# Filler products on the matmul engine, a shorter threshold search, four earlier weight loads and another split of the last norm

## The diff under test

A helper issues products of a matrix of ones with a constant tile of 320 columns into an otherwise unused psum bank; nobody reads them. It is called with 75 products at the end of the HGRN2 group, 26 in the last projection's stage, 14 before the affinities are turned, 7 in each of the 14 search rounds, 4 behind them, 26 behind the positions and 34 behind the first list. In a search round VectorE now adds up `low` and a base for the next thresholds while the counts are summed, so that the next thresholds follow from the hits in one operation instead of two; every round keeps its own thresholds and results, and the final threshold is the largest one that passed. Four of the seven first weight slots (4, 5, 6, 2) are asked for once the last projection has read its weights, the other three where all seven were; SyncE asks for the search's constants without waiting for the stage to end. In the last norm VectorE multiplies by g and GpSimd adds b (VectorE adds it from row block 11 on), where GpSimd multiplied 13 blocks and VectorE added b to all; ScalarE's roots and normalizations of the last expert are put into other steps.

```diff
+        def keep_clock_pe(pe, bank, n):
+
+            for _ in range(n):
+                pe.matmul(ps[bank][:, 0:320], onesR, zsel_t[:, :], start=True, stop=True)
...
                 square_sum_hg_pe(pe, n)
+            pe.wait_ge(s_oa, 16)
+            keep_clock_pe(pe, 7, 75)
...
                     project_pe(pe, t, w_o, s_wom)
+                if t == 16:
+                    keep_clock_pe(pe, 7, 26)
...
         def rt_sp(sp):
+            sp.wait_ge(s_wom, 16)
             sp.dma_start(out=grp, in_=c_grp).then_inc(s_rtc, 16)
             sp.dma_start(out=Fb(0, 2048), in_=c_iota).then_inc(s_rtc, 16)
...
         def rt_pe(pe):
+            keep_clock_pe(pe, 5, 14)
             pe.wait_ge(s_rv, 5)
             for h in range(2):
                 ins = pe.transpose(ps[3][:, 128 * h:128 * h + 128], aff[:, 128 * h:128 * h + 128], ident)
             ins.then_inc(s_aft, 1)
             pe.wait_ge(s_rtc, 32)
             for it in range(NITER):
-                pe.wait_ge(s_bis, 5 * it + 4)
+                keep_clock_pe(pe, 5, 7)
+                pe.wait_ge(s_bis, 6 * it + 3)
                 pe.wait_ge(s_rex, it + 2)
                 pe.matmul(ps[it % 2][:, 0:3], grp, cnt3, start=True, stop=True).then_inc(s_cnt, 1)
+            keep_clock_pe(pe, 5, 4)
...
             ins.then_inc(s_pos, 1)
+            keep_clock_pe(pe, 5, 26)
...
-                quarter, n = 4.0 ** -(it + 1), 5 * it
+                quarter, n = 4.0 ** -(it + 1), 6 * it
                 total = ps[it % 2][:, 0:3]
-                dve.wait_ge(s_bis, n + 2)
+                dve.wait_ge(s_bis, n + 1)
                 for i in range(2):
-                    dve.tensor_scalar((maskT, under)[i], affT, thr3[:, i:i + 1], 0.0, ALU.is_lt, ALU.add, accum_out=cnt3[:, i:i + 1]).then_inc(s_bis, 1)
+                    dve.tensor_scalar((maskT, under)[i], affT, thr3[it][:, i:i + 1], 0.0, ALU.is_lt, ALU.add, accum_out=cnt3[:, i:i + 1]).then_inc(s_bis, 1)
+                dve.scalar_tensor_tensor(low, hits, 4.0 * quarter, low, ALU.mult, ALU.add).then_inc(s_bis, 1)
+                dve.wait_ge(s_bis, n + 4)
+                dve.scalar_tensor_tensor(base3, step3, quarter / 4, low.broadcast_to([128, 3]), ALU.mult, ALU.add).then_inc(s_bis, 1)
 
                 dve.wait_ge(s_cnt, it + 1)
-                dve.scalar_tensor_tensor(over3, total, 1.0, most3, ALU.mult, ALU.is_le, accum_out=hits).then_inc(s_bis, 1)
-                dve.wait_ge(s_bis, n + 5)
-                dve.scalar_tensor_tensor(low, hits, quarter, low, ALU.mult, ALU.add).then_inc(s_bis, 1)
+                dve.scalar_tensor_tensor(over3[it], total, 1.0, most3, ALU.mult, ALU.is_le, accum_out=hits).then_inc(s_bis, 1)
                 dve.wait_ge(s_bis, n + 6)
-                dve.scalar_tensor_tensor(thr3, step3, quarter / 4, low.broadcast_to([128, 3]), ALU.mult, ALU.add).then_inc(s_bis, 1)
+                if it + 1 < NITER:
+                    dve.scalar_tensor_tensor(thr3[it + 1], hits.broadcast_to([128, 3]), quarter, base3, ALU.mult, ALU.add).then_inc(s_bis, 1)
+
+            dve.tensor_tensor(passed, passed, tested, ALU.mult).then_inc(s_bis, 1)
+            dve.wait_ge(s_bis, 6 * NITER + 1)
+            dve.tensor_reduce(low, passed, axis=AX.X, op=ALU.max).then_inc(s_bis, 1)
+            dve.wait_ge(s_bis, 6 * NITER + 2)
             dve.tensor_scalar(maskT, affT, low, None, ALU.is_ge).then_inc(s_rv, 1)
...
-        def moe_w_pool(pool, f0, f1):
-            for f in range(f0, f1):
-                if f == 248:
-                    for t in range(4):
-                        chosen_rows_pool(pool, t)
...
-                if 251 <= f < 254:
-                    base_gain_pool(pool, f - 251)
...
             list_pe(pe, 0)
+            keep_clock_pe(pe, 5, 34)
...
-            act.wait_ge(s_lnr, R3 + 2 * (b // 8))
-            for t in range(a, b):
+
+        def base_xhat_act(act, *chunks):
+            for t in chunks:
+                act.wait_ge(s_lnr, R3 + 2 * (t // 8) + 2)
                 act.activation(shift3[:, t:t + 1], mean3[:, t:t + 1], AF.Copy, scale=rstd3[:, t:t + 1]).then_inc(s_lnn, 1)
 
-        def base_xhat_act(act, t):
-            act.wait_ge(s_lnn, N3 + t + 1)
-            if t >= NZ:
-                act.wait_ge(s_cr[1 if t < 10 else 2], 64 if t < 10 else 96)
-            act.activation(zb[t], acc[:, t, :], AF.Identity, bias=shift3[:, t:t + 1], scale=rstd3[:, t:t + 1]).then_inc(s_lnx, 1)
...
-        def base_gain_pool(pool, t):
-            if t == 0:
-                pool.wait_ge(s_lnp, 32)
-            pool.wait_ge(s_lnx, X3 + t + 1)
-            pool.tensor_tensor(zb[t], zb[t], gB, ALU.mult).then_inc(s_l3g, 1)
+            for t in chunks:
+                act.wait_ge(s_lnn, N3 + t + 1)
+                if t >= NZ:
+                    act.wait_ge(s_cr[1 if t < 10 else 2], 64 if t < 10 else 96)
+                act.activation(zb[t], acc[:, t, :], AF.Identity, bias=shift3[:, t:t + 1], scale=rstd3[:, t:t + 1]).then_inc(s_lnx, 1)
+
+        def base_bias_pool(pool, t):
+            pool.wait_ge(s_l3g, t + 1)
+            pool.tensor_tensor(zb[t], zb[t], bB, ALU.add).then_inc(s_l3p, 1)
 
         def base_gain_dve(dve, t):
-            if t == NG:
-                dve.wait_ge(s_rows, 4)
-            dve.wait_ge(s_lnx, X3 + t + 1)
-            dve.tensor_tensor(zb[t], zb[t], gP, ALU.mult).then_inc(s_l3w, 1)
-
-        def base_bias_dve(dve, t):
             if t == 0:
                 dve.wait_ge(s_rows, 2)
-            if t < NG:
-                dve.wait_ge(s_l3g, t + 1)
-            else:
-                dve.wait_ge(s_l3w, t - NG + 1)
+            dve.wait_ge(s_lnx, X3 + t + 1)
+            dve.tensor_tensor(zb[t], zb[t], gP, ALU.mult).then_inc(s_l3g, 1)
+
+        def base_bias_dve(dve, t):
+            if t == NPB:
+                dve.wait_ge(s_rows, 4)
+            dve.wait_ge(s_l3g, t + 1)
             dve.tensor_tensor(zb[t], zb[t], bP, ALU.add).then_inc(s_l3b, 1)
 
         def base_dve(dve, fb):
-            if fb == 10:
-                base_bias_dve(dve, 0)
-                base_bias_dve(dve, 1)
-            elif fb == 11:
-                base_bias_dve(dve, 2)
-            elif fb == 12:
-                base_bias_dve(dve, 3)
-                base_bias_dve(dve, 4)
-            elif fb == 13:
-                base_bias_dve(dve, 5)
-            elif fb == 14:
-                base_bias_dve(dve, 6)
-                base_bias_dve(dve, 7)
+            if fb == 8:
+                base_gain_dve(dve, 0)
+                base_gain_dve(dve, 1)
+            elif fb > 8:
+                base_gain_dve(dve, fb - 7)
...
         def base_act(act, fb):
+            if fb == 8:
+                act.wait_ge(s_scv, 480)
+                act.wait_ge(s_lnp, 32)
+                for i in range(2):
+                    act.copy(ps[6 + i], gB[:, i * 512:(i + 1) * 512]).then_inc(s_rows, 1)
             if 1 <= fb <= 8:
                 base_square_act(act, 2 * fb - 2)
                 base_square_act(act, 2 * fb - 1)
@@ -2081,20 +2095,20 @@
                 base_rstd_act(act, 0, 8)
             elif 5 <= fb < 8:
                 base_xhat_act(act, fb - 5)
-            elif fb == 8:
+            elif fb == 9:
                 base_rstd_act(act, 8, 16)
                 base_xhat_act(act, 3)
-                act.wait_ge(s_scv, 480)
-                act.wait_ge(s_lnp, 32)
-                for i in range(2):
-                    act.copy(ps[6 + i], bB[:, i * 512:(i + 1) * 512]).then_inc(s_rows, 1)
-            elif 9 <= fb < 15:
-                base_xhat_act(act, 2 * fb - 14)
-                base_xhat_act(act, 2 * fb - 13)
-            elif fb == 15:
+            elif fb == 10:
+                base_xhat_act(act, 4, 5)
+            elif 10 < fb < 14:
+                base_xhat_act(act, fb - 5)
+            elif fb == 14:
+                base_xhat_act(act, 9, 10)
                 act.wait_ge(s_hid, 256)
                 for i in range(2):
-                    act.copy(ps[4 + i], gB[:, i * 512:(i + 1) * 512]).then_inc(s_rows, 1)
+                    act.copy(ps[4 + i], bB[:, i * 512:(i + 1) * 512]).then_inc(s_rows, 1)
+                base_xhat_act(act, 11, 12)
+                base_xhat_act(act, 13, 14, 15)
...
-            for t in BASE[8:]:
-                if t >= NG:
-                    base_gain_dve(dve, t)
+            base_gain_dve(dve, 9)
+            base_gain_dve(dve, 10)
+            base_gain_dve(dve, 11)
+            for t in range(NPB, 16):
+                if t + 1 < 16:
+                    base_gain_dve(dve, t + 1)
                 base_bias_dve(dve, t)
             for cc in range(2):
-                last_rows_dve(dve, cc)
+                dve.wait_ge(s_lnx, X3 + 16 + cc + 1)
+                dve.tensor_tensor(agt[:, cc, :], agt[:, cc, :], gP, ALU.mult).then_inc(s_l3g, 1)
+            dve.wait_ge(s_l3g, 18)
+            dve.tensor_tensor(agt[:, 1, :], agt[:, 1, :], bP, ALU.add).then_inc(s_l3b, 1)
...
         def last_pool(pool):
-            for t in range(3, NG):
```

(67 more changed lines are left out.)

## The program it belongs to

```python
h = layer_norm(x, emb_ln_g, emb_ln_b)
mix = concat([hgrn2_group(...), diff_attention_group(...)]) @ w_mix_out
h = layer_norm(ALPHA * h + mix, ln1_g, ln1_b)
h = layer_norm(ALPHA * h + memory_cross_attention(h, mem, ...), ln2_g, ln2_b)
aff = softmax(h @ w_router)                      # 2048 tokens x 16 experts
gates, idx = top_k(swapaxes(aff, 1, 2), 256)     # each expert chooses 256 tokens
xs = h[idx]
y = (silu(xs @ w_gate) * (xs @ w_up)) @ w_down * gates   # hidden width 2048
moe = zeros_like(h).at[idx].add(y)
h = layer_norm(ALPHA * h + moe, ln3_g, ln3_b)
```

## Where the time went without the edit

| what | before |
|---|---|
| time, median of 3 runs | 2534.01 us (2529.88 to 2538.3) |
| profiled execution: its time, its span | 2518.88 us, 2517.3 us |
| TensorE busy (products) | 2191.5 us, 87% |
| VectorE, ScalarE, GpSimd busy | 1335.4, 925.3, 481.0 us |
| moved by DMA | 508.06 MB, mean 202 GB/s |

### Its profile

One profiled execution on the slowest core, in us unless ns is written; L12 is line 12 of the kernel. 1 busy time (PEld: TensorE's weight loads), 2 busy tenths in 40 slices (PEclk: granted clock), 3 DMA queues, 4 the chain that ended last, 5 costly groups with the idle time before them and its releaser, 6 DMA issues.

```text
span 2517.3 us, 39458 instructions; the slowest of 8 cores (2505.3 to 2517.3 us)
## 1 busy us (share of the span) xinstructions
PE 2191.5 (87%) x12059; PEld 1774.7 (70%) x12059; DVE 1335.4 (53%) x2496; ACT 925.3 (37%) x1611; POOL 481.0 (19%) x781
## 2 busy tenths in 40 slices
PE   5999999898888899996498898989988998888883
PEld 4755555467776787786487787878877787777773
DVE  5557777848885443465323444534444344444465
ACT  5468777856775454432111111111111111111145
POOL 0000000004442000001022222222222222222246
PEclk9979999999997999996599999999999999999997
DMA  8010001010112232114899999999999999999997
GB/s 244 29 26 13 13 13 42 1 40 27 35 35 76 84 101 85 51 76 143 261 336 337 336 335 336 339 338 338 335 337 340 337 338 334 340 339 337 337 331 275
DMA packets 105842, 508.06 MB, mean 202 GB/s; under 512 B 15573, under 2 KB 16618, under 8 KB 71274
## 3 DMA queue, kind: packets, MB, share of 16 engines
q0 software_dynamic: 90432, 461.78, 57.4%
q1 hardware_dynamic: 15210, 43.76, 5.4%
HBM read 484.51 MB, written 26.21 MB: 203 GB/s over the span
## 4 chain that ended last, share of the span: by engine, by line
PE 64%; DMA 12%; DVE 11%; issue 6%; ACT 5%; POOL 1%; DVEq 1%; PEld 0%; ACTq 0%; PEldq 0%; SPq 0%; POOLq 0%
PE psum L1776 14%; DMA SR<-w_gate_up 9%; PE psum L1803 7%; PE psum L392 6%; PE psum L512 6%; PE psum L1199 5%; PE psum L1789 4%; PE psum L499 4%; DVE acc L1924 4%; PE psum L1745 3%; DMA RB<-w_gate_up 2%; PE psum L483 2%; PE psum L238 2%; PE psum L1761 2%; PE psum L847 1%
## 5 line engine op out<-in xcount | busy, mean ns | idle before, releaser
L1776 PE MATMUL psum<-RB,SR 128*128 128x256 f32 x3264 | 451.4, 293 | 35.3 <-DMA SR<-w_gate_up 33.7
L1776 PEld LDWEIGHTS psum<-RB,SR 128*128 128x128 f32 x3264 | 428.7, 199 | 63.2 <-issue 55.5
L1907 DVE TENSOR_TENSOR RB<-sgt,psum 128x256 fp32r<-128x256 f32 x256 | 107.6, 420 | 624.9 <-ACT sgt L1846 611.3
L1846 ACT ACTIVATE sgt<-psum 128x256 f32<-128x256 f32 x256 | 98.1, 383 | 844.5 <-PE psum L1776 838.2
L1924 DVE TENSOR_TENSOR acc<-acc,psum 128x512 f32<-128x512 f32 x448 | 286.8, 680 | 0.8 <-PE psum L1803 0.6
L1803 PE MATMUL psum<-RB 128*128 128x512 f32 x960 | 273.5, 407 | 14.8 <-DVE RB L1914 10.9
L599 ACT ACTIVATE SR<-psum 128x1024 fp32r<-128x1024 f32 x256 | 257.0, 1026 | 75.7 <-PE psum L499 68.0
L1712 POOL DMA_DIRECT2D SR<-w_down x204 | 108.8, 533 | 704.8 <-PE psum L1789 688.8
L392 PE MATMUL psum<-RA,SR 128*128 128x512 f32 x896 | 229.0, 404 | 3.5 <-DVEq L150 1.8
L1789 PE MATMUL psum<-SR,RB 128*128 128x512 f32 x816 | 221.8, 394 | 7.5 <-DVE RB L1907 6.4
L637 DVE TENSOR_TENSOR zacc<-zacc,SR 128x1024 f32<-128x1024 f32 x160 | 195.9, 1224 | 34.4 <-ACT SR L599 24.3
(11 more groups left out here) (315 smaller groups left out, 3278.0 us busy)
## 6 DMA issues: line engine op xcount, KB each, us to landing
SR<-w_gate_up POOLq DMA_DIRECT2D x204, 1024.0 KB
SR<-w_down POOLq DMA_DIRECT2D x204, 512.0 KB
RB<-w_gate_up POOLq DMA_DIRECT2D x52, 1024.0 KB, 47.0
RB<-w_down POOLq DMA_DIRECT2D x52, 512.0 KB, 47.7
x<-x SPq DMA_DIRECT2D x16, 512.0 KB, 7.1
SR<-w_hg POOLq DMA_DIRECT2D x16, 512.0 KB, 4.0
kvw<-w_kv POOLq DMA_DIRECT2D x16, 512.0 KB, 3.9
h<-wos SPq DMA_DIRECT2D x16, 512.0 KB, 2.6
```

Of the source, the lines that this page charges most:

```text
L1776: ins = pe.matmul(ps[4 + f % 2][:, h * 256:(h + 1) * 256], wgu_b[i][:, h, j, :], xs3[ex % 2][:, j, :], start=j == 0, stop=j == 7)
```

## A guess before measuring

The weight stream was taken to bound the kernel from about 1250 us on. About 23 us before the experts, 2 at the HGRN2 end and 4 in the tail made 29, less 2 for overrunning fillers: 2507 us, range 2498 to 2524.

## Timing with the edit

New time over old: 0.9966, so close to no change.

The kernel after takes 2525.07 us (median of 20 runs) against 2535.2 us for the kernel before (20 runs beside them). The ratio is 0.9966 with a 95% interval of 0.9951 to 0.9982: 8.6 us faster (0.0034 x 2535; 4.6 to 12.4 by the interval), where 27 us were forecast. Some executions of every kernel fall into a slower state, with a lower granted clock on half or all of the cores, and the ratios here compare only the executions outside it, so that they differ a little from the ratio of the medians. The profiled execution spans 2521.0 us on its slowest core, core 1.

A forecast was written before the change was run, and what follows sets the result against it.

The forecast's parts named there:

- Ahead of the experts 23 us: Path to the first expert: search, first list, router's end, positions, transposes, first step and constants wait together save about 23 us.
- the tail: After the last product: 2 us from GpSimd's multiplications leaving the path, 2 us from ScalarE's spread-out roots.
- the HGRN2 end: End of the HGRN2 group: gives back about 2 us of half-clock products.
- the bound: Experts: weight stream at 337 GB/s fills the DMA engines over 1000 us; four earlier slots alone do not shorten it.
- the 1.5 us wait for the search's constants: Before the search: it waited some 1.5 us for its constants, which were to come earlier.
- the clock at the router's end: Router's last products and transposes, about 9 us: halving them at full clock gives 4.5 us.
- positions, gap, list, transposes, first step: Search to first expert step, at full clock: list 3.5 us, positions 1.5, transposes of gathered rows 2, first step's products 2.
- the search: Search rounds: one VectorE operation fewer and a halved count product save 0.55 us x 14 = 7.7 us.
- a ScalarE gain: Counted with the tail: 2 us for ScalarE's spread-out roots.

## Afterwards

### Why the prediction was wrong

The forecast was 2507 us, 27 us under the kernel before; measured were 2525.07, which is 8.6 us under by the ratio. The sign and the frame were right, and six terms of the sum were not. Ahead of the experts 23 us were forecast and 6.8 measured; the 4 us of the tail and the 2 us at the HGRN2 end did not come at all. The two largest misses stand ahead of the search: the search's constants landed later instead of earlier (about 5 us), and TensorE's clock was lost once more before the router's last products (about 4 us).

**The main cause of the gain.** From the last projection to the first expert step it is 92.5 us before and 85.7 after, as a mean over the cores: the threshold search is 6.0 us shorter (34.7 to 28.7), first list to first step 4.1 us shorter (18.6 to 14.5), and the search's constants come 3.4 us later. The experts behind it keep their 1241 us (1241.4 and 1241.0), so the earlier first step is not given back there; with 0.4 us from the experts and 0.9 lost in the tail (32.2 to 33.1) the stretches come to 6.3 us, inside the measured 4.6 to 12.4. With all fillers taken out, the search took 31.0 us: 3.7 of its 6.0 us are the shorter round, 2.3 the clock. The whole path to the first step was then 91.3 us, and the kernel at 1.0009 of the kernel before (0.9981 to 1.0036): the fillers' clock is worth about 5 us of the gain.

**Right: the bound.** The prediction said that the weight stream bounds the experts and that four earlier slots shorten nothing by themselves. With all seven slots asked for late again, first list to first step was 14.8 us against 14.5, on a stream at a DMA share of 1.05.

**Wrong: the 1.5 us wait for the search's constants, "which now come earlier".** They are asked for earlier and land later. Between the request and the landing of the 1 MB row lie 16 us instead of 6.5, since 6 MB of the four early slots are under way. From the turning of the affinities to the first count it took 7.3 us instead of 3.9, where a fall by 1.5 was forecast. Counted from the last projection, the row is asked for 8.6 us earlier and lands 1.3 us later; the first round's seven fillers stand behind the wait for it and put the count off by another 1.8 us. The step that failed is that the prediction looked at the time of the request and not at what else moved onto the DMA engines at that moment, nor at which fillers the wait holds back. Two runs isolate it: with the 64 KB group matrix, which is all that the search needs, on its own semaphore the stretch was 2.5 us, and with the slots asked for late 2.3 us; the 1.5 us forecast come out there. That is an error of 5 us in this kernel and the largest that one edit removes. The Trainium skill states the rule in "DMA: Bandwidth & Descriptors", section "Issuing engines are not separate DMA queues": requests of SyncE and GpSimd end on the same 16 engines and interleave. The trace agrees: 64 KB from SyncE's queue took 11.0 us beside GpSimd's weights, and 3.6 us without them.

**Wrong: the clock at the router's end (4.5 us forecast, about 0.5 measured).** The prediction took it that fillers in this stage give the router's last products full clock. TensorE's products there, in the kernel before, core 0, and in the kernel after, core 4:

```profile
1159.45 1.94 PE L238 MATMUL psum<-ident,wos 128*128 128x128 f32 x8 [3.31 <-DVE wos L1527]
1161.18 3.43 PE L1487 MATMUL psum<-hgx,h2c 128*128 128x16 f32 x16
1164.97 1.94 PE L238 MATMUL psum<-ident,wos 128*128 128x128 f32 x8 [0.36 <-DVE wos L1527]
1166.70 6.85 PE L1487 MATMUL psum<-hgx,h2c 128*128 128x16 f32 x32
```

```profile
1143.86 4.05 PE L164 MATMUL psum<-zsel,onesR 128*128 128x320 f32 x26
...
1148.63 1.86 PE L1496 MATMUL psum<-hgx,h2c 128*128 128x16 f32 x16
1152.37 1.62 PE L243 MATMUL psum<-ident,wos 128*128 128x128 f32 x8 [1.89 <-DVE wos L1536]
1153.79 6.85 PE L1496 MATMUL psum<-hgx,h2c 128*128 128x16 f32 x32
```

The 26 fillers (L164) stand in the gap of one step and give the 16 products behind it full clock (1.86 us instead of 3.43). But they take 4.05 us where 3.31 were idle, TensorE then waits 1.89 us for VectorE's next rows instead of 0.36, and that second gap is open. The windows of the kernel after, core 4, show it (us; busy of TensorE, weight loads, VectorE, ScalarE, GpSimd; granted clock, DMA share, GB/s):

```profile
1148.00:1152.30 4.30, 2.48 (x24) 2.38 (x22) 3.05 (x3) 0.59 (x1) 0.00 (x0) 1.00 1.04 338
1152.30:1161.00 8.70, 8.37 (x41) 8.32 (x41) 0.87 (x8) 0.59 (x1) 0.00 (x0) 0.52 1.05 362
1161.00:1165.00 4.00, 4.00 (x16) 3.95 (x16) 2.11 (x11) 0.42 (x1) 3.71 (x7) 0.50 0.97 268
```

TensorE was busy for 2.48 of 4.30 us, and from there the clock is at its lower level (0.5, 1.2 GHz); the router's last 32 products took 6.85 us, as before. With 12 fillers more in that gap they took 3.83, and the way from the last projection to the router's last product fell from 19.9 us before to 15.9: the size of the term was near, and its filling was missing. The Trainium skill, "TensorE: Matmul & The Clock Gate", section "Part 1: The HAM clock gate (the "warmup" mystery)", lists two states, 1.2 GHz when idle and 2.4 GHz when busy. The trace agrees with the two levels: the windows above are granted 1.00, then 0.52 and 0.50, and the 32 products of the first expert's list took 6.98 us before and 3.48 us after. But a busy TensorE did not bring the upper one back at once: it was busy for 8.37 of 8.70 us and then for all 4.00 us of the third line, with 14 fillers, and the clock stayed at 0.52 and 0.50.

**Too high: positions, gap, list, transposes, first step (9 us forecast, about 4 measured).** As means over the cores, the list's 32 products fell from 6.96 to 3.86 us (3.1 of 3.5 forecast), the transposes of the gathered rows, with their waits, from 4.2 to 3.0 (1.2 of 2), the positions from 3.20 to 2.78 (0.4 of 1.5) and the first step's 32 products from 5.1 to 4.8 (0.3 of 2): on part of the cores these still ran at half clock. The 26 fillers ahead of the list filled 5.5 us where TensorE had been idle for 4.9, and gave back 0.6. Threshold to first list is 11.6 us against 11.4, first list to first step 14.5 against 18.6.

**Slightly too high: the search (7.7 us forecast, 6.0 measured).** A round fell from 2.66 to 2.17 us, 0.49 of the 0.55 us reckoned, and there are 13 from first to last count where the sum took 14. The first ones ran with fillers at half clock (2.1 us for seven), and each delayed its count.

**Wrong: the tail (4 us forecast, 0.5 us lost: 0.9 behind the last product, less 0.4 in the experts).** Two steps failed. The prediction read 9.38 us of GpSimd on the chain as a time in which VectorE ran dry. VectorE did not; the kernel before, core 7, timeline of VectorE after the last product:

```profile
2486.85 2.34 DVE L2059 TENSOR_TENSOR acc<-acc,psum 128x1024 f32<-128x1024 f32 x2
2489.11 1.21 DVE L2050 TENSOR_TENSOR acc<-acc,psum 128x1024 f32<-128x1024 f32 x1
2490.43 2.35 DVE L2059 TENSOR_TENSOR acc<-acc,psum 128x1024 f32<-128x1024 f32 x2
2492.70 1.22 DVE L2050 TENSOR_TENSOR acc<-acc,psum 128x1024 f32<-128x1024 f32 x1
```

It works without a pause longer than 0.2 us. The new split leaves VectorE the same fifteen operations there, which take 17.6 us instead of 18.3, and adds a serial one of 2.36 us on GpSimd: 33.1 us against 32.2. And ScalarE's spread roots free TensorE from one stall of 5.7 us, but TensorE then waits for weights. Last expert, TensorE's longest wait on core 0, before and after (us in total, times, longest):

```profile
PE psum L1789 <- DVE RB L1907: 5.7, 1, 5.7
```

```profile
PE psum L1796 <- DMA SR<-w_gate_up: 6.9, 3, 3.0
```

Before and after, the experts took 1241.4 and 1241.0 us. With the last norm put back as it was, they took 1256.5 us on a chip where three kernels with the new one took 1255.5, 1255.9 and 1260.4. The prediction had named the stream as the bound and then counted a ScalarE gain inside it.

**Wrong: 2 us at the HGRN2 end.** The 75 fillers changed no stretch: 16.7 us to the mixer's first product with and without them.

**The range** of 2498 to 2524 missed by 1 us. It took the likeliest value of each term as if they could not all fail on one side, though several of them (router, search, positions, list, transposes, first step) hung on one assumption, that the clock stays up wherever fillers are put.

**Open.** Why the clock stood near 0.5 while TensorE was full of fillers (0.50 and 0.54 behind the router), and why one kernel's experts took 1260.4 us on the slower chip, on a stream of 330 to 333 GB/s.

### What to carry to other kernels

When a load is moved earlier, list what else is in flight at that moment and who waits for it: a 64 KB constant that shares a semaphore with 1 MB, beside 6 MB of weights, cost about 5 us of a chain that was 12.7 us shorter without that cost (92.5 to 79.8). And a filler that stands behind a wait delays what follows it. Where a stream is the bound, only what lies before its restart and behind its last use counts; a stall removed inside it turns into a wait for the stream. And count the operations of the engine that works through the tail, not the name that the chain shows, before a new split is given a price.

### What the runs showed of the hardware that was not expected

- Fillers do not always hold the clock. 24 products of 320 columns behind 32 products of 16 columns and a gap of 0.26 us took 6.49 us, 0.27 us each, against 0.16 us each at full clock (26 of them took 4.05 us in the gap of the last projection).
- The weight stream ran at 330 to 334 GB/s per core on one chip and at 336 to 338 in the executions that were not on it, at the same DMA share of 1.05 to 1.06. That is about 15 us of this kernel (1241 against 1256), nearly twice the effect of the change.
- The cores of one execution reach the routing up to 12 us apart in the same program (the router's last product starts at 1161.2 to 1173.2 us before the change), so the slowest core's trace mixes that luck with the change; means over the cores repeated to 1 us when the kernel after was run again, but for the constants (1.6 us).
